# A decoder trunk whose GEMMs walk the token columns from the last to the first

### Which function is being tuned?

```python
h = rmsnorm(x, norm_mix)
parts = jnp.split(h @ w_in, IN_SPLITS, axis=-1)          # 2048 x 11776
branch_a = (b_gate * conv_y) @ w_conv_out                # 1024 x 2048
branch_b = att.reshape(n, t, ATT_W) @ w_attn_out         # 512 x 2048
x = x + (sigmoid(gate_a) * branch_a + sigmoid(gate_b) * branch_b) @ w_out
h = rmsnorm(x, norm_ffn)
up, gate = jnp.split(h @ w_ffn_in, 2, axis=-1)           # 2048 x 11264
x = x + (silu(dwconv3_causal(gate) + b) * up) @ w_ffn_down   # 5632 x 2048
```

### What was edited?

In `chunk`, the accumulator and the three moving operands are addressed with a step of -1 along the tokens, from the last to the first. Element by element the result lies where it lay. The stationary operands, `first_chunk` and all readers of `acc` stay as they are.

```diff
+            def backwards(rows):
+
+                return rows[:, ::-1]
+
             def chunk(quad, s, group, first, last, m_hi, m_lo, kt):
...
-                    out = acc[:, m, 0:T]
+                    out = backwards(acc[:, m, 0:T])
                     for k in range(2):
-                        pe.matmul(out, w_hi[:, slot, k, cols], m_hi[:, kt + k, :], start=first and k == 0, stop=False)
-                        pe.matmul(out, w_hi[:, slot, k, cols], m_lo[:, kt + k, :], start=False, stop=False)
-                        mm = pe.matmul(out, w_lo[:, slot, k, cols], m_hi[:, kt + k, :], start=False, stop=last and k == 1)
+                        pe.matmul(out, w_hi[:, slot, k, cols], backwards(m_hi[:, kt + k, :]), start=first and k == 0, stop=False)
+                        pe.matmul(out, w_hi[:, slot, k, cols], backwards(m_lo[:, kt + k, :]), start=False, stop=False)
+                        mm = pe.matmul(out, w_lo[:, slot, k, cols], backwards(m_hi[:, kt + k, :]), start=False, stop=last and k == 1)
```

### What does the profiler show before the change?

How to read it: one execution, slowest core, us unless ns; L and a number is a source line. 1 busy time by engine, 2 the same in 40 slices (tenths; PEclk the granted TensorE clock), 3 DMA queues, 4 the chain that set the end, 5 groups by cost and what they waited for, 6 DMA issues and landing times.

```text
span 1559.4 us, 32031 instructions
## 1 busy us (share of the span) xinstructions
PE 1527.8 (98%) x12354; PEld 1512.0 (97%) x12354; DVE 895.9 (57%) x1057; ACT 693.6 (44%) x761; POOL 75.8 (5%) x145
## 2 busy tenths in 40 slices
PE   8999999999989999999999999989999999999997
PEld 8999999999988889999999999989999999999997
DVE  8646455756655434676665555664444656556554
ACT  7444444434444334444554444443333444444452
POOL 2000001002130000010000000000000000000000
PEclk9999999999999999999999999999999999999998
DMA  8867576557986636555577777775555666565552
GB/s 276 276 179 250 178 228 184 150 150 200 258 246 198 215 112 201 175 162 188 176 243 243 230 232 222 244 240 163 178 183 176 169 188 183 173 184 183 184 176 97
DMA packets 145141, 307.79 MB, mean 197 GB/s; under 512 B 10145, under 2 KB 10273, under 8 KB 144561
## 3 DMA queue, kind: packets, MB, share of 16 engines
q1 hardware_dynamic: 139120, 268.73, 56.2%
q0 software_dynamic: 5952, 38.12, 7.6%
HBM read 301.39 MB, written 26.38 MB: 210 GB/s over the span
## 4 chain that ended last, share of the span: by engine, by line
PE 96%; DVE 2%; issue 1%; ACT 0%; DMA 0%; SPq 0%; DVEq 0%; ACTq 0%
PE acc L919 31%; PE acc L920 31%; PE acc L921 31%; PE side L1058 1%; DVE w_lo L554 1%; PE side L1012 1%; PE side L991 1%; DMA raw<-w_in 0%; ACT w_hi L356 0%; DVE yg L900 0%; PE side L1003 0%; DVE tf L809 0%; PE side L978 0%; DVE tf L813 0%; DVE gate_a L731 0%
## 5 line engine op out<-in xcount | busy, mean ns | idle before, releaser
L554 DVE TENSOR_TENSOR w_lo<-raw,w_hi 128x1024 fp32r<-128x1024 f32 x503 | 617.2, 1236 | 546.5 <-ACT w_hi L356 544.4
L356 ACT ACTIVATE w_hi<-raw 128x1024 fp32r<-128x1024 f32 x503 | 530.0, 1059 | 742.1 <-PE acc L921 680.8
L919 PE MATMUL acc<-h_hi,w_hi 128*128 128x264 f32 x2872 | 821.5, 286 | 6.6 <-DVE gate_a L731 4.6
L921 PE MATMUL acc<-h_hi,w_lo 128*128 128x264 f32 x2872 | 817.5, 285 | 0.2 <-issue 0.2
L920 PE MATMUL acc<-h_lo,w_hi 128*128 128x264 f32 x2872 | 817.6, 285 | 0.0
L919 PEld LDWEIGHTS acc<-h_hi,w_hi 128*128 128x128 f32 x2872 | 542.8, 189 | 9.1 <-DVE gate_a L731 5.2
L920 PEld LDWEIGHTS acc<-h_lo,w_hi 128*128 128x128 f32 x2872 | 541.9, 189 | 0.1
L921 PEld LDWEIGHTS acc<-h_hi,w_lo 128*128 128x128 f32 x2872 | 540.7, 188 | 0.4 <-issue 0.4
L919 PE MATMUL acc<-f_hi,w_hi 128*128 128x264 f32 x704 | 201.1, 286 | 4.0 <-DVE f_lo L871 4.0
L921 PE MATMUL acc<-f_hi,w_lo 128*128 128x264 f32 x704 | 200.8, 285 | 1.2 <-issue 1.2
L920 PE MATMUL acc<-f_lo,w_hi 128*128 128x264 f32 x704 | 200.8, 285 | 0.0
(11 more groups left out here) (188 smaller groups left out, 851.6 us busy)
## 6 DMA issues: line engine op xcount, KB each, us to landing
raw<-w_in SPq DMA_DIRECT2D x183, 512.0 KB, 4.2
raw<-w_ffn_in SPq DMA_DIRECT2D x176, 512.0 KB, 4.1
raw<-w_ffn_down SPq DMA_DIRECT2D x88, 512.0 KB, 4.2
raw<-w_out SPq DMA_DIRECT2D x32, 512.0 KB, 4.5
s_kv<-cache POOLq DMA_DIRECT2D x16, 1020.0 KB, 9.1
raw<-w_conv_out SPq DMA_DIRECT2D x16, 512.0 KB, 4.6
raw<-w_attn_out SPq DMA_DIRECT2D x8, 512.0 KB, 4.7
s_kv<-cache POOLq DMA_DIRECT2D x8, 508.0 KB, 5.0
```

The source lines that it names most:

```text
L356: act.activation(w_hi[:, s % RING], raw[:, s % RING], ACT.Copy).then_inc(hi_ready, 1)
L554: dve.tensor_tensor(w_lo[:, s % RING], raw[:, s % RING], w_hi[:, s % RING].bitcast(F32), ALU.subtract).then_inc(lo_ready, 1)
L919: pe.matmul(out, w_hi[:, slot, k, cols], m_hi[:, kt + k, :], start=first and k == 0, stop=False)
L921: mm = pe.matmul(out, w_lo[:, slot, k, cols], m_hi[:, kt + k, :], start=False, stop=last and k == 1)
```

### How long did it take before?

| | before |
|---|---|
| time, median of 3 runs | 1557.56 us (1556.78 to 1562.81) |
| profiled execution, span | 1559.4 us |
| TensorE matmuls busy | 1527.8 us (98%) |
| TensorE weight loads busy | 1512.0 us (97%) |
| VectorE busy | 895.9 us (57%) |
| ScalarE busy | 693.6 us (44%) |
| mean granted TensorE clock | 0.993 |

### What was expected?

The prediction took TensorE to bound the kernel where the change acts. Its sum, 12,072 matmuls times 0 ns on the path, left the time at 1,558 us, range 1,551 to 1,620 us.

### Faster or slower?

Run time stayed within half a per cent, down by 0.39%.

| | before | after |
|---|---|---|
| time, median of 20 runs | 1558.47 us (1555.46 to 1565.56) | 1552.40 us (1547.59 to 1558.39) |
| ratio, 95% interval | | 0.9961 (0.9950 to 0.9971) |
| span of the profiled execution | 1559.4 us | 1552.4 us |
| TensorE matmuls busy | 1527.8 us | 1522.6 us |
| VectorE / ScalarE busy | 895.9 / 693.6 us | 894.8 / 692.9 us |

The kernel became 0.39% faster, 6.1 us. The same number of instructions runs (32,031), and VectorE and ScalarE do the same work.

A forecast was written before the change was run, and what follows sets the result against it.

The forecast's parts named there:

- That TensorE bounds the stages where the change acts: In the 70 us w_out stretch TensorE is busy all 70.00 us, VectorE 45.62, ScalarE 33.27, the DMA engines 0.57.
- a matmul starts every 121.5 ns in the w_out projection: TensorE finishes 576 matmuls in the 70 us w_out stretch, with 264 columns at 2.4 GHz taking 110 ns of each interval.
- That nothing else moves: Whole kernel: no instruction added or removed, weights and tile handovers unchanged, TensorE waits (5.0 us at most for one releaser) unmoved.
- 12,072 times 0 ns: All turned matmuls, 4,024 on each of three lines: same bytes at the same distance, so no time change on the path.
- the other 11.5: The ns of each matmul interval that are not columns; only a chance effect on them was seen as possibly faster.
- The slow rival: Downward moving read or accumulator write at half rate: 110 ns more per matmul, 1,328 us; most of slower's 0.32 chance.
- one to four cycles might be lost at each start: At the start of each turned matmul, a loss of 5 to 20 us in all, which the range takes in.
- no mechanism for faster beyond a chance effect on the 11.5 ns: For the turned matmuls, no reason seen for a gain except by chance; faster by over 0.5% had chance 0.06.
- within 0.5%: Whole kernel time: the outcome of a change no larger than 0.5% either way, given chance 0.62.

### Why was the prediction wrong?

The prediction was about 1,558 us, no change, with a range of 1,551 to 1,620 us. The measured 1552.40 us lies in that range, but the kernel did become faster, by 0.39% (0.29 to 0.50%), and no change had been the forecast.

**That TensorE bounds the stages where the change acts, and that a matmul starts every 121.5 ns in the w_out projection: right.** TensorE stays busy for 70.00 of 70 us there before and after, so every nanosecond of the interval comes through to the end; over the whole kernel the mean interval was 121.75 ns.

**That nothing else moves: right for the instructions and the other engines.** The instruction count is 32,031 both times, and VectorE and ScalarE are busy for 894.8 and 692.9 us against 895.9 and 693.6.

**That each matmul keeps its cost, "12,072 times 0 ns": wrong, and this is the step that failed.** The reasoning was that the same bytes are touched at the same distance. By the prediction's own reckoning 110 ns of the 121.5 are columns, and the other 11.5 were named and then taken as fixed without a reason. They are not a constant. In the stretches at a granted clock of 0.50 the interval is 220 ns (48 of 50 before), which is 264 columns at 1.2 GHz with nothing over; the excess appears only at 2.4 GHz, and there it depends on the place of the operands. Before, the interval between two starts ran from about 115 to 130 ns, in a pattern that repeats every 8 rows of the activations, that is 33 times 256 bytes. With the weights moved by 128 bytes and the activations kept at their place modulo 256 bytes, the pattern turned by four rows (the step of 127.2 ns after rows 7 and 15 came, as 126.4 and 127.0, after rows 3 and 11). So part of the interval depends on how the moving row lies against the weights being loaded meanwhile. Turning the row round touches the same bytes but starts 1,052 bytes higher and goes the other way: the mean fell from 121.75 to 121.35 ns, 4.8 us over 12,072 matmuls. The term of the sum should have been -0.40 ns a matmul and not 0.

**The main cause of the measured outcome** is therefore the moving operand's read in SBUF, and of it the pairing of direction and place. With the moving rows alone turned round, the kernel took 1553.65 us against 1559.85 us and had the same 121.35 ns; with the accumulator alone turned round it took 1560.23 us and had 121.75 ns. It is not that downwards is the better direction. With the rows one element (4 bytes) further up, reading downwards took 124.31 ns per matmul and 1584.91 us; with the rows 28 bytes further up, reading upwards took 120.38 ns and 1544.73 us. Over all eight shifts of the rows by 0 to 7 elements the upward read averaged 122.8 ns and the downward one 123.9. The rows of this kernel all start on a multiple of 32 bytes, and there downwards happens to be 0.4 ns the cheaper.

**That the forecast came so near is luck of that place.** With the rows 7 elements higher the same reversal would have gone from 120.3 to 125.7 ns a matmul, by the groups that were read there in one execution each; over 12,072 matmuls that is an estimated 65 us slower.

**The slow rival, one column in two cycles downwards and about 2,886 us: did not occur.** Neither the moving read nor the accumulator write lost its rate. That one to four cycles might be lost at each start was allowed for on the slow side only; the effect is of that size, about 1 cycle of 2.4 GHz for 0.4 ns, and went the other way. The sentence that there is "no mechanism for faster beyond a chance effect on the 11.5 ns" pointed at the right place, but gave it no weight in the forecast of the time. The chances fared better: the gain of 0.39% lies in the outcome "within 0.5%", which had 0.62.

**Still open:** why a given distance between the two reads costs what it does. That the distance to the weights counts, and a period of about 16 bytes, are shown; a mechanism (which access waits for which) is not, nor why the cost is gone at half the clock. With one row kept for a whole phase the intervals still cycled through up to three values (125.0, 118.3, 123.3 ns), and the same row gave 121.7 ns in three groups of matmuls and 126.7 in a fourth, so the place alone does not set the cost. That TensorE's weight load is the partner follows from moving the weight tiles, and from the pattern's turning as well where VectorE, ScalarE and GpSimd were idle; it was not tried with a kernel whose weight loads were changed alone. The other 1.3 us of the 6.1 us lie within the uncertainty of the ratio.

### What carries over to other kernels?

Where TensorE is busy throughout and its interval per matmul is above the columns it streams, the remainder deserves a look of its own: take the intervals between the starts of consecutive matmuls from the trace and list them by the row of the moving operand. If they follow the address, shifting the activations by a few elements against the weights is a change of layout only. Here 28 bytes were worth 15 us of 1,560 where the rows are read upwards; with 4 bytes and rows read downwards the kernel took 25 us more than before, 33 more than the changed kernel. A change that turns a direction or moves a tile also moves such a pattern, so a difference of half a per cent after it says nothing about the direction itself. Stretches at the full clock are the ones to read: at half the clock the effect was not there.

### What was not expected of the hardware?

- The 4-byte place of a moving float32r row moved the interval of a 128 by 264 matmul between 120.3 and 124.9 ns upwards and between 121.3 and 125.7 ns downwards, at a granted clock of 1.00. Upwards it nearly repeats every 16 bytes, downwards within 1.1 ns.
- At a granted clock of 0.50 place and direction made no difference: 220 ns between starts in all 57 intervals of the kernel with 120.38 ns at full clock, and in all 27 of the one with 124.31.
- The interval depends on the place of the moving row relative to the weights modulo 256 bytes: moving the weights by 128 bytes turned the pattern by four rows and left its mean at 121.76 ns. It did so too in the intervals with VectorE, ScalarE and GpSimd idle.
- Descending moving rows ran within 5% of ascending ones at every shift (the widest gap was 125.7 against 120.3 ns); the descending accumulator made no measurable difference (1560.23 against 1559.85 us).
- The mean length of a matmul in the profile stayed at 285.3 to 285.4 ns while its interval fell by 0.40 ns; with the rows 28 bytes further up and an interval of 120.38 ns it fell to 282.6 ns.
